# Expert outputs of the last layer's first six pairs kept in DRAM by slot, in place of one-hot products

**Profile.** How to read it: one execution, slowest core, us unless ns; L and a number is a source line. 1 busy time by engine, 2 the same in 40 slices (tenths; PEclk the granted TensorE clock), 3 DMA queues, 4 the chain that set the end, 5 groups by cost and what they waited for, 6 DMA issues and landing times.

```text
span 1074.9 us, 10583 instructions
## 1 busy us (share of the span) xinstructions
PE 1026.7 (96%) x4366; PEld 552.6 (51%) x4366; DVE 395.9 (37%) x710; ACT 136.9 (13%) x303; POOL 58.0 (5%) x105
## 2 busy tenths in 40 slices
PE   6999999999998999999999999999999799999996
PEld 5757555668564543333333855565864333333332
DVE  5203345721243243332443415663032434444443
ACT  4010001411010011001111000041020011111111
POOL 3001110000001000000000011110000100000000
PEclk9999999999999999999999999999999899999998
DMA  8964233164048899999999642424463599999994
GB/s 338 425 265 154 93 145 112 49 235 156 1 157 323 364 391 422 416 422 422 417 421 420 275 157 82 154 82 162 170 235 124 216 422 420 421 420 421 421 422 175
DMA packets 43385, 293.58 MB, mean 273 GB/s; under 512 B 5312, under 2 KB 5568, under 8 KB 10560
## 3 DMA queue, kind: packets, MB, share of 16 engines
q1 hardware_dynamic: 37536, 266.41, 61.4%
q10 hardware_dynamic: 4640, 22.19, 5.3%
q0 software_dynamic: 1152, 4.19, 1.0%
HBM read 283.33 MB, written 9.44 MB: 272 GB/s over the span
## 4 chain that ended last, share of the span: by engine, by line
PE 89%; DMA 4%; DVE 3%; ACT 1%; issue 1%; SPq 0%; POOL 0%; POOLq 0%; DVEq 0%; ACTq 0%
PE bank L831 19%; PE bank L506 13%; PE bank L669 10%; PE bank L883 10%; PE bank L516 9%; PE bank L532 5%; PE bank L534 5%; PE bank L888 5%; DMA ring<-in_w_experts 3%; PE bank L598 3%; PE bank L496 2%; PE bank L721 1%; PE bank L734 1%; PE bank L750 1%; DMA ring<-in_w_mix 1%
## 5 line engine op out<-in xcount | busy, mean ns | idle before, releaser
L831 PE MATMUL bank<-ring,hT 128*64 128x512 f32 x704 | 181.6, 594 | 0.0
L506 PE MATMUL bank<-ring,hT 128*128 128x512 f32 x320 | 140.3, 592 | 0.0
L669 PE MATMUL bank<-ring,hT 128*128 128x512 f32 x256 | 112.1, 594 | 0.0
L831 PEld LDWEIGHTS bank<-ring,hT 128*64 128x64 f32 x704 | 57.7, 137 | 94.9 <-issue 94.9
L516 PE MATMUL bank<-hT,ring 128*128 128x256 f32 x448 | 97.4, 379 | 0.8 <-DVE hT L1333 0.8
L1605 DVE TENSOR_TENSOR x<-bank,x 128x512 f32<-128x512 f32 x64 | 44.3, 692 | 138.1 <-PE bank L888 138.1
L506 PEld LDWEIGHTS bank<-ring,hT 128*128 128x128 f32 x320 | 59.6, 190 | 68.0 <-issue 67.9
L516 PEld LDWEIGHTS bank<-hT,ring 128*128 128x128 f32 x448 | 84.9, 190 | 12.8 <-issue 1.4
L669 PEld LDWEIGHTS bank<-ring,hT 128*128 128x128 f32 x256 | 48.0, 190 | 57.7 <-issue 56.8
L883 PE MATMUL bank<-ring,Vx 128*64 128x512 f32 x208 | 59.1, 603 | 2.7 <-ACT Vx L1096 2.2
L883 PE MATMUL bank<-ring,work 128*64 128x512 f32 x256 | 57.5, 602 | 2.2 <-ACT work L1096 2.2
(11 more groups left out here) (252 smaller groups left out, 1140.6 us busy)
## 6 DMA issues: line engine op xcount, KB each, us to landing
ring<-in_w_experts SPq DMA_DIRECT2D x160, 1024.0 KB, 13.6
ring<-in_w_mix SPq DMA_DIRECT2D x60, 1024.0 KB, 8.1
late<-in_w_experts SPq DMA_DIRECT2D x12, 1024.0 KB, 17.2
keys<-in_w_experts SPq DMA_DIRECT2D x10, 1024.0 KB, 16.8
work<-in_w_experts SPq DMA_DIRECT2D x10, 1024.0 KB, 20.5
late<-in_w_mix ACTq DMA_DIRECT2D x4, 2048.0 KB, 10.7
rot<-by_slot ACTq DMA_DIRECT2D x14, 512.0 KB, 8.1
by_slot<-late ACTq DMA_DIRECT2D x1, 4096.0 KB, 33.0
```

The lines of the kernel that those rows point to most:

```text
L506: last = nc.tensor.matmul(b[:, :], lhs[:, c, m * P:(m + 1) * P], w[:, c, :], start=(c == 0), stop=(c == C - 1))
L669: last = nc.tensor.matmul(held[name[1:], n, m][:, :], hT[:, c, m * P:(m + 1) * P], w[:, c, :], start=(c == 0), stop=(c == C - 1))
L831: last = nc.tensor.matmul(banks[2 + g][b2 * CAP:(b2 + 1) * CAP, :], rows_T_of(p)[:, c, b2 * CAP:(b2 + 1) * CAP], w, start=(c == 0), stop=( ...
```

**Starting point.**

| | us |
|---|---|
| device time, median of 3 (lowest, highest) | 1078.14 (1077.1, 1078.3) |
| profiled execution, its own time | 1076.83 |
| its span in the profile | 1074.9 |
| TensorE matmuls busy | 1026.7 (96%) |
| VectorE busy | 395.9 (37%) |
| ScalarE busy | 136.9 (13%) |
| GpSimd busy | 58.0 (5%) |
| weight stream (queue q1): 266.41 MB | 61.4% of 16 engines' span |

**Reference program.**

```python
def hierarchical_moe(h, w_rg, w_re, w_gate, w_up, w_down):
    ...
    top_v, top_i = lax.top_k(e_in, TOP_K_IN_GROUP)            # 2 of 4 experts in the token's group
    e_w = jax.nn.softmax(top_v, axis=-1) * g_w
    ids = g_sel[:, None] * EXPERTS_PER_GROUP + top_i
    gates = jnp.einsum('nk,nke->ne', e_w, jax.nn.one_hot(ids, N_EXPERTS, dtype=F32))
    hg = jnp.einsum('nd,edf->nef', t, w_gate)                 # D 1024 to FF 512
    hu = jnp.einsum('nd,edf->nef', t, w_up)
    act = (jax.nn.silu(hg.astype(F32)) * hu.astype(F32) * gates[..., None]).astype(t.dtype)
    y = jnp.einsum('nef,efd->nd', act, w_down)                # FF 512 to D 1024, summed over experts
    return y.reshape(B, S, D).astype(h.dtype)

# at the end of each layer, and once behind the last
x = x + hierarchical_moe(rms_norm(x, norm_ffn[l]), ...)
return rms_norm(x, norm_final)
```

**Patch.** In the last layer the first six pairs (`STORED` is 0 for layer 0 and 6 for layer 1) leave out the gated one-hot matrix, its transposes and copy, the four products and VectorE's four adds. ScalarE instead stores each pair's `yrows` (512 KB) into the DRAM tensor `y_by_slot`. Late in pair 6 GpSimd gathers rows back by token, four indirect transfers (two token tiles, first and second expert), into `xs` and `rot`; slots of pairs 6 and 7 point to a row of zeros. At the start of pair 7 VectorE adds the four tiles to `x`, each times its token's weight. Pairs 6 and 7, and layer 0, keep the products.

```diff
+STORED = (0, PAIRS - 2)
+
+
+def summed_at_once(layer, p):
+
+    return p >= STORED[layer]
...
+        y_rows = STORED[DEPTH - 1] * P
+        y_by_slot = nc.dram_tensor("y_by_slot", (y_rows + 1, D), F32, kind="Internal").ap()
...
+        def stored(m, k):
+
+            return rot[:, k * D:(k + 1) * D] if m else xs[:, k, :]
...
-                    pe.wait_ge(r_hot[L], p + 2)
-                    if p:
-                        pe.wait_ge(r_added[L], 4 + 4 * p)
-                    for m in range(M):
-                        last = nc.tensor.transpose(banks[7][:, m * P:(m + 1) * P], gated[:, m, :], ident[:, :])
-                    routed_job(last)
+                    sums = summed_at_once(L, p)
+                    nth = p - STORED[L]
+                    if sums:
+                        pe.wait_ge(r_hot[L], nth + 2)
+                        if nth:
+                            pe.wait_ge(r_added[L], 4 + 4 * nth)
+                        for m in range(M):
+                            last = nc.tensor.transpose(banks[7][:, m * P:(m + 1) * P], gated[:, m, :], ident[:, :])
+                        routed_job(last)
...
-                    for n, m in out_order(p):
-                        pe.wait_ge(r_evac[L], 4 * p + 3 + n)
+                    for n, m in out_order(p) if sums else ():
+                        pe.wait_ge(r_evac[L], evac + 1 + n)
                         routed_job(nc.tensor.matmul(banks[OUT_BANK[n][m]][:, :], gatedT[:, m, :], yrows[:, n * W:(n + 1) * W],
...
+            act.dma_start(y_by_slot[y_rows:y_rows + 1, :], S[0:1, :, :, :].rearrange("p m a t -> p (m a t)")).then_inc(zero_row, 16)
...
+                    if STORED[L] and 0 < p <= STORED[L]:
+                        act.wait_ge(y_sent, 16 * p)
                     for n in range(2):
-                        act.wait_ge(r_jobs[L], ROUTED[p, f"down{n}"])
+                        act.wait_ge(r_jobs[L], ROUTED[L][p, f"down{n}"])
                         nc.scalar.activation(yrows[:, n * W:(n + 1) * W], banks[5 + n][:, :], ACT.Copy).then_inc(r_evac[L], 1)
+                    if not sums:
+                        act.wait_ge(r_evac[L], evictions(L, p + 1))
+                        act.dma_start(y_by_slot[p * P:(p + 1) * P, :], yrows[:, :]).then_inc(y_sent, 16)
...
+                    if STORED[L]:
+                        pool.wait_ge(zero_row, 16)
+                        pool.wait_ge(stored_slots, 1)
+                        pool.wait_ge(r_sent[L], 16 * 2 * M)
+                        pool.wait_ge(y_sent, 16 * STORED[L])
+                        pool.wait_ge(r_jobs[L], ROUTED[L][PAIRS - 2, "rows1"])
+                        for m in range(M):
+                            for k in range(2):
+                                nc.gpsimd.indirect_dma_start(out=stored(m, k), out_offset=None, in_=y_by_slot,
+                                                             in_offset=bass.IndirectOffsetOnAxis(ap=storedi[:, 2 * m + k:2 * m + k + 1], axis=0))\
+                                  .then_inc(y_back, 16)
...
+                if STORED[L]:
+                    link(V.tensor_scalar(storedf, slotf[:, :, :].rearrange("p m k -> p (m k)"), float(y_rows), None, ALU.min))
+                    V.tensor_copy(storedi, storedf).then_inc(stored_slots, 1)
...
-                    inner = Chain(dve, r_chain[L], ROUTED_LINKS * p + 1)
-
-                    for m in range(M):
+                    inner = Chain(dve, r_chain[L], links(L, p) + 1)
+                    sums = summed_at_once(L, p)
+                    nth = p - STORED[L]
+                    if STORED[L] and nth == 0:
+                        slots_link(V.tensor_scalar(slotf[:, :, :], slotf[:, :, :], float(y_rows), None, ALU.subtract))
+                    for m in range(M) if sums else ():
                         V.tensor_scalar(hot1[:, m, :], columns[:, :], slotf[:, m, 0:1], w1[:, m:m + 1], ALU.is_equal, ALU.mult)
                         last = V.tensor_scalar(gated[:, m, :], columns[:, :], slotf[:, m, 1:2], w2[:, m:m + 1], ALU.is_equal, ALU.mult)
-                    inner.link(last)
-                    V.tensor_scalar(slotf[:, :, :], slotf[:, :, :], float(P), None, ALU.subtract)
-                    V.tensor_tensor(gated[:, :, :], gated[:, :, :], hot1[:, :, :], ALU.add).then_inc(r_hot[L], 1)
-                    dve.wait_ge(r_hot[L], p + 2)
-
-                    taken(r_jobs[L], ROUTED[p, "gate"])
+                    if sums:
+                        inner.link(last)
+                        V.tensor_scalar(slotf[:, :, :], slotf[:, :, :], float(P), None, ALU.subtract)
+                        V.tensor_tensor(gated[:, :, :], gated[:, :, :], hot1[:, :, :], ALU.add).then_inc(r_hot[L], 1)
+                        dve.wait_ge(r_hot[L], nth + 2)
+                    if STORED[L] and p + 1 == PAIRS:
+                        dve.wait_ge(y_back, 16 * 2 * M)
+                        for k in range(2):
+                            for m in range(M):
+                                V.scalar_tensor_tensor(x[:, m, :], stored(m, k), (w1, w2)[k][:, m:m + 1], x[:, m, :], ALU.mult, ALU.add).then_inc(stored_added, 1)
+                            dve.wait_ge(stored_added, 2 * k + 2)
...
-                    taken(r_jobs[L], ROUTED[p, "down1"])
-                    for n, m in out_order(p):
-                        dve.wait_ge(r_jobs[L], ROUTED[p, f"out{n}{m}"])
+                            rows_transposed(p + 1, c2, ROUTED[L][p, f"rows{c2}"])
+                    taken(r_jobs[L], ROUTED[L][p, "down1"])
+                    for n, m in out_order(p) if sums else ():
+                        dve.wait_ge(r_jobs[L], ROUTED[L][p, f"out{n}{m}"])
```

More of the change, by code:

```diff
@@ L149, in out_order, with routed_counts @@
     return [(n, m) for n in range(2) for m in range(M)] if p + 1 < PAIRS else [(n, m) for m in range(M) for n in range(2)]
-def routed_counts():
+STORED = (0, PAIRS - 2)
+def summed_at_once(layer, p):
+    return p >= STORED[layer]
+def routed_counts(layer):
     done = {(0, "first0"): 1, (0, "first1"): 2}
     for p in range(PAIRS):
-        more = p + 1 < PAIRS
-        for name in ("gate", "up", "weights", "rows0" if more else None, "act", "rows1" if more else None,
-                     "down0", "down1") + tuple(f"out{n}{m}" for n, m in out_order(p)):
+        more, sums = p + 1 < PAIRS, summed_at_once(layer, p)
+        for name in ("gate", "up", "weights" if sums else None, "rows0" if more else None, "act", "rows1" if more else None,
+                     "down0", "down1") + tuple(f"out{n}{m}" for n, m in out_order(p) if sums):
             if name:
@@ L161, in routed_counts, with evictions, links @@
     return done
-ROUTED = routed_counts()
+ROUTED = [routed_counts(layer) for layer in range(DEPTH)]
+def evictions(layer, p):
+    return sum(4 if summed_at_once(layer, i) else 3 for i in range(p))
+def links(layer, p):
+    return sum(ROUTED_LINKS if summed_at_once(layer, i) else ROUTED_LINKS - 1 for i in range(p))
 class Chain:
@@ L215, in trunk @@
         sm = sb("sm", [P, 112])
-        wsm = sb("wsm", [P, 242])
+        wsm = sb("wsm", [P, 250])
         early = PT[:, 2, 6:8, :].rearrange("p a t -> p (a t)")
@@ L313, in trunk @@
         rows_zeroed = sem("rows_zeroed")
+        zero_row, y_sent, y_back = sem("zero_row"), sem("y_sent"), sem("y_back")
+        stored_slots = sem("stored_slots")
+        stored_added = sem("stored_added")
+        slots_moved = sem("slots_moved")
         r_slots = per_layer("r_slots")
@@ L383, in trunk @@
         most = wsm[:, 241:242].bitcast(I32)
+        storedf = wsm[:, 242:246]
+        storedi = wsm[:, 246:250].bitcast(I32)
         one2 = PT[:, 1, 0, 0:64].rearrange("p (m k n) -> p m k n", m=M, k=2)
@@ L875, in routed @@
                         rows_transposes(p + 1, 1)
-                    pe.wait_ge(r_evac[L], 4 * p + 2)
+                    evac = evictions(L, p) + (2 if sums else 1)
+                    pe.wait_ge(r_evac[L], evac)
                     for n in range(2):
@@ L925, in routed_banks @@
                 def routed_banks():
-                    pe.wait_ge(r_added[L], 4 * PAIRS + 4)
+                    pe.wait_ge(r_added[L], 4 * (PAIRS - STORED[L]) + 4)
                 def dense_start():
@@ L1090, in routed @@
                 def routed(p):
-                    act.wait_ge(r_jobs[L], ROUTED[p, "gate"])
+                    act.wait_ge(r_jobs[L], ROUTED[L][p, "gate"])
                     nc.scalar.activation(rexp_of[L], banks[2][:, :], ACT.Exp, scale=-1.0).then_inc(r_gexp[L], 1)
-                    act.wait_ge(r_jobs[L], ROUTED[p, "weights"])
-                    nc.scalar.activation(gatedT, banks[7][:, 0:M * P].rearrange("p (m t) -> p m t", m=M), ACT.Copy).then_inc(r_evac[L], 1)
-                    act.wait_ge(r_jobs[L], ROUTED[p, "act"])
+                    sums = summed_at_once(L, p)
+                    if sums:
+                        act.wait_ge(r_jobs[L], ROUTED[L][p, "weights"])
```

(48 more changed lines are left out.)

**Effect.** Run time went up by 1.2%.

The changed kernel took 1091.29 us (median of 4, 1089.89 to 1091.81) against 1078.18 us before (median of 4). The ratio is 1.0122, 95% interval 1.0107 to 1.0137: 13.1 us slower. The profiled execution took 1091.81 us, its span is 1089.6 us (before 1074.9).

A forecast was written before the change was run, and what follows sets the result against it. The prediction took the last layer to be bound by the bytes of a full weight stream, with TensorE close behind. It summed 1078.1 us before and 12.5 us for the added traffic to 1090.6 us, range 1085 to 1097.

The forecast's parts named there:

- The stream as the bound: Last layer's expert pairs: bound by weight bytes, DMA engines full until the last weights, TensorE close behind at 34.66 of 35 us.
- The size: Last layer's DMA engines: stores and gathers add 5.24 MB, which take 12.5 us at 421 GB/s.
- The split between stores and gathers: Last layer's added traffic: six stores are 3.15 MB (7.5 us), four gathers 2.10 MB (5.0 us), the gathers counted whole.
- The adds under the last pair's weights: Before pair 7's gating: adding the gathered rows should hide under that pair's weight loads, at no cost.
- The tail behind the last weights stays the same: After the last weights land: half the down product, the last four one-hot products and the norm remain, with unchanged time.
- The clock: In the tail: TensorE's waits could lower its clock, for one to three us more, outside the sum.
- TensorE will just wait for weights in every pair: Last layer's pairs: about 22 us of products taken from TensorE shorten nothing, as it waits for weights instead.

**Why the prediction came true, and where its steps were off.**

The prediction was 1090.6 us, 12.5 us over the kernel before; measured were 1091.29 us, 13.1 us over it.

The main cause: in the last layer the weight stream keeps all 16 DMA engines full at about 421 GB/s, and the change puts 5.24 MB more on them. With the one-hot products removed and none of the traffic added the kernel took 1076.87 us beside 1077.35 us of the kernel before (ratio 0.9994, interval 0.9980 to 1.0008). With all products kept and only the traffic added it took 1089.59 us (ratio 1.0117, 1.0085 to 1.0148). The changed kernel does both and took 1091.29 us beside 1078.18 us (ratio 1.0122, 1.0107 to 1.0137). So the traffic costs some 12 to 13 us, and the saved work brings nothing that can be measured.

- The stream as the bound. The prediction took the last weight transfer, landing at about 1058.2 us in the trace before, for what ends last, with TensorE busy 34.66 of 35 us yet not the limit. That held. In the changed kernel TensorE is busy 31.95 us in the same stretch and the rate is unchanged at 421 GB/s; its matmuls wait 24.6 us for weights in the last layer, against 0.4 us before. Of the 22 us that were taken from it, its busy time shows only 10.7: the gate and up products took 124.33 us where they took 109.17, in part at the lower clock. Neither changed when the last weights landed.

- The size, 12.5 us for 5.24 MB at 421 GB/s. The last weight transfer landed at 1058.20 us before and at 1072.05 us after, 13.85 us later. Of these, 1.5 us were there when the stream set in again, behind the filling of the slots: its first transfer was sent for at 854.16 and at 855.63 us. 12.4 us remain, which is the term. The rows of the first transfer (start us, us, engine, line, operation) and of the last two (us from issue to landing; the last was sent for at 1028.18 and at 1036.99 us), before and after:

```profile
854.16 0.80 SPq L454 DMA_DIRECT2D late<-in_w_experts  x2
...
DMA to landing us min/median/max: 27.9/29.0/30.0
```

```profile
855.63 0.80 SPq L484 DMA_DIRECT2D late<-in_w_experts  x2
...
DMA to landing us min/median/max: 33.1/34.1/35.1
```

  The 1.5 us stem almost wholly from the kernel's opening, which differed by up to 4 us between the profiles of these kernels and was longest in the changed one; why is open. The Trainium skill, "DMA: Bandwidth & Descriptors", section "Issuing engines are not separate DMA queues", says that transfers started by ScalarE, SyncE and GpSimd run on the same 16 engines and interleave. This case agrees: stores from ScalarE, gathers from GpSimd and weights from SyncE together still make 421 GB/s.

- The split between stores and gathers. The prediction gave 7.5 us to the stores (3.15 MB) and 5.0 us to the gathers (2.10 MB). From the first transfer of this stream to the landing of its last, the traces show 204.0 us in the kernel before and 204.8 with neither products nor traffic; 211.5 with the stores alone; 216.6 with stores and gathers but no adds, 216.5 with all products kept, 216.4 in the changed kernel. So the stores cost 6.7 to 7.5 us and the gathers 5 us, as their bytes say. The medians agree less closely: with the stores alone the kernel took 1083.43 us, 6.6 us over the one without traffic; with the gathers and their wait as well it took 1090.11 us, 6.7 us more. The four and five executions behind these medians spread over 3.8 and 4.8 us, so a difference of 1 to 2 us from the bytes is not shown by them for either step.

- The adds under the last pair's weights. They were expected to hide, and did: VectorE was ready 2.29 us before the up product came, and without the adds the kernel took 1090.11 us, which the interval cannot tell from the changed kernel. The margin is luck in part, as a lower clock made the up product 2.8 us longer (below). At the full clock VectorE would have been some 0.5 us late, an estimate, and still ahead of the last weights.

- "The tail behind the last weights stays the same: half the down product". This step missed, by 0.9 us. From the landing of the last weights to the end the profile has 17.6 us, before 16.7. In the changed kernel that landing is no longer on the chain: the chain goes through the second half of the last pair's up weights, which landed at 1059.66 us, and the up product behind it, 9.35 us. So the whole last down product, 32 records in 7.09 us, begins at 1071.27 us; before, 10 records were done early and 22 followed the landing, in 5.36 us. The three kernels without gathers have the old end, 16.7 us in each; the three with gathers have the new one, 17.0 to 18.1 us. While the gathers ran, the 1 MB weight halves landed 3.6 to 3.8 us apart instead of 2.5, and the up weights came later by it. So the longer tail came with the gathers.

- The clock. The prediction allowed one to three us for a lower clock at the end; 0.9 us came. In the last pair TensorE waits 4.42 us for the second half of an up unit; the granted clock is 0.50 (1.2 GHz) from 1059 to 1063 us, back at 1.00 (2.4 GHz) by 1065, and the 30 records take 9.35 us. The rows of the changed kernel (bounds, length, busy us of PE, PEld, DVE, ACT and POOL, granted clock, DMA share, GB/s):

```profile
1045.00:1053.00 8.00, 8.00 (x34) 2.71 (x34) 4.16 (x10) 0.00 (x0) 0.00 (x0) 1.00 1.01 414
...
1056.00:1059.00 3.00, 0.00 (x0) 0.00 (x0) 1.82 (x2) 0.00 (x0) 0.00 (x0) 0.74 1.02 422
1059.00:1063.00 4.00, 3.29 (x8) 1.00 (x10) 3.75 (x5) 0.00 (x0) 0.00 (x0) 0.50 1.00 418
...
1065.00:1069.00 4.00, 4.00 (x19) 1.15 (x15) 1.86 (x2) 0.00 (x0) 0.00 (x0) 1.00 1.00 416
```

  Where the clock stayed up, the chain shows 64 records of both such products in 13.91 us, so 30 in about 6.5 us, an estimate. The dip cost TensorE 2.8 us. Most of it passed while the down weights were still landing: without it the down product could have begun at about 1068.4 us and met the last weights as before. So, by this estimate, the dip accounts for the 0.9 us of the tail and no more. The traces of the three kernels with gathers bear this out: the product took 8.79, 9.35 and 9.84 us, and the end came 17.0, 17.6 and 18.1 us after the last landing. No run with the gathers kept the clock up at this place, so this is read from traces and not tested by itself. The Trainium skill, "TensorE: Matmul & The Clock Gate", section "HAM oscillation — how this bites in real kernels", describes a kernel whose matmuls restart at the low clock behind each wait for a transfer. The rows above agree with it; elsewhere in the changed kernel it happened at three more of its eight waits of over 1 us, and not at the other four.

- "TensorE will just wait for weights in every pair". Too strong: the first three of the eight pairs, 0 to 2, ran without such a wait, 23.1 us from pair to pair where it was 26.8 before, on weights loaded ahead. The first wait, 1.60 us, comes in pair 3 at 929.03 us, and from pair 4 on a pair takes 31 to 35 us, the stream's pace with the traffic on it. The waits begin later, and the end is the same.

**What to carry to other kernels.**

When two resources are both nearly full, find which one ends last, and price a change in that one alone: here 22 us off a TensorE that was busy 99% of the time were worth nothing, and 5 MB on the DMA engines cost 12 us. A way through DRAM is then paid at the stream's rate, here its bytes over 421 GB/s, even for stores that nobody waits for. A quick proof is a pair of kernels: one with only the work removed, one with only the traffic added.

**What the runs showed of the hardware.**

Beside a full weight stream the gathers of 512 KB landed 9.7 and 14.8 us after their issue (medians of the two into `xs` and the two into `rot`), while the scatters of the same size early in the layer took 4.5 us, and the 512 KB stores 8.2 us. The rate of the 16 engines hardly moved with the mix: 421 GB/s from 910 to 1050 us both before and after the change, 422 in the kernel with the stores alone, and 419 in the changed kernel from 1037 to 1057 us, while the gathers ran.

The mean granted clock over the span hides what happens behind single waits: it was 0.984 in the changed kernel's profile and 0.990 in that of the kernel with the products removed and no traffic. In the changed kernel's last layer TensorE waited eight times for weights for over 1 us. The clock fell to 0.50 at the waits of 3.90, 2.22, 3.85 and 4.42 us (it was down from about 962 to 965, 982 to 986, 1023 to 1030 and 1057 to 1064 us) and stayed at 1.00 at those of 1.60, 3.39, 2.48 and 2.09 us. The length of the wait alone does not order them.
